# Index projections on inputs without the first norm's factor, in a hybrid attention decoder step on one NeuronCore

## The chip, the cores and the metric

One core of one Trainium2 chip. The metric is the device time of one execution in microseconds; a kernel's time is the median of its runs. TensorE multiplies matrices, VectorE (DVE) and ScalarE (ACT) do elementwise work, GpSimd (POOL) and SyncE (SP) here mostly issue DMAs. All data is float32.

## What is computed

One step of a two-layer decoder trunk for a prompt of 512 tokens and 8 × 8 sample tokens (T = 576 columns, model width 1024 = 8 chunks of 128 rows), with caches in pages of 128 keys, 16 pages for each of 8 samples. Only the start of layer 0 matters here:

```python
def rms_norm(x, g, eps=NORM_EPS):
    y = xf * lax.rsqrt(jnp.mean(xf * xf, axis=-1, keepdims=True) + eps)
    return (y * g.astype(jnp.float32)).astype(x.dtype)
# layer 0
h = rms_norm(x, p['norm_mix_pre'][layer])
a_q, a_k, a_v, i_q, i_k, i_w, b_q, b_k, b_v = split_cols(h @ w_in, AB_SECTIONS)
i_q = rope(i_q.reshape(bsz, t, IDX_HEADS, IDX_DIM), pos)
i_k = rope(i_k.reshape(bsz, t, 1, IDX_DIM), pos).reshape(bsz, t, IDX_DIM)
logits = jnp.einsum('bthd,bsd->bths', q_idx, k_idx) * IDX_DIM ** -0.5
score = jnp.einsum('bth,bths->bts', w_idx, jax.nn.relu(logits))
_, sel = lax.top_k(score, n_sel)
```

So an indexer scores all keys, and each query attends to the keys with the highest scores. After it come sparse attention, stick-breaking attention, an MLP, and layer 1 with differential attention and another MLP.

## The kernel before

Every engine has one program, and the engines wait for each other by semaphores. Activations lie transposed, features on partitions and the 576 tokens along the row. A *product* is one output block of 128 features: 8 chunks of weights times two halves of 288 tokens, which the trace shows as 32 matmuls of 288 columns (line 601). Weights stream through a ring of four blocks of 512 KB (`wring`), asked for by GpSimd; block g may be asked for when product g − 4 is done. Products alternate between the PSUM areas `ps[0]` and `ps[1]`, so product j waits until ScalarE has copied product j − 2 out (`dense_out`).

**The start.** SyncE loads constants, gains, the page table and the inputs `xs` in four DMAs (line 483). For each chunk k, ScalarE squares it (line 1316) and TensorE sums the squares over features with a matrix of ones (line 572, `first_stats`). ScalarE makes the factor `rstd` from the sum by a logarithm and an exponential (lines 1318 and 1320). VectorE multiplies each chunk by gain and factor into `hs` (line 1783, `pre_norm`), and the products read `hs`.

**The index products.** The first five products (N_I = 5) are the index keys with the head weights, and four blocks of index queries. Between them TensorE rotates the block before (line 769), which needs ScalarE's copy (line 1487); VectorE puts the rotation together with cosine and sine (lines 2047 to 2056). After product 2 the head weights `iw_t` are transposed (lines 841 and 842). All rotations write to `ps[2]`, so each waits until VectorE has read the one before.

**The pages of index keys.** 8 samples × 16 pages of 32 KB, each asked for alone by `load_index_keys` (line 427) after its number is read from the page table. `load_index_keys(eng, p, s, h, sem)` asks for 8 pages; p is the pair of samples, s the one of the pair, h the half. SyncE asks for s = 0 of all four pairs, GpSimd for s = 1 of pairs 0 and 1 ahead of the weight blocks 4 and later, ScalarE for s = 1 of pairs 2 and 3, eight pages before product 0's copy and eight behind each of the copies of products 0, 1 and 2. After its pages SyncE asks for the value weights (line 492) and the first cache pages (line 441).

**The score units.** A handwritten order sets TensorE and ScalarE:

```python
ORDER_I = "P0 P1 P2 S0 P3 P4 P5 S1 P6 P7 P8 S2 P9 P10 N S3 P11".split()
```

P units score prompt queries (TensorE line 803, ScalarE line 1461, VectorE line 2006 adds them up by head); an S unit scores a pair of samples against all its pages (TensorE line 819, ScalarE line 1466) and waits for these pages; N is for new keys. Two buffers between ScalarE and VectorE let ScalarE's unit k start when VectorE has done unit k − 2. Then TensorE adds up the samples' scores (line 863), VectorE copies them (line 2078) and searches the top-k threshold (lines 2092 to 2111), and TensorE goes on with the 13 other products of layer 0, which read the same `hs`.

Of the kernel before, what the change touches and what calls it, by code (L numbers as in the profile page):

```python
# [135 lines left out]
def trunk(nc, x_t, weights, w_v_ab, gains, subln, lambdas, const, pages, kidx, kv_ab, kv_c,  # L136
          y_t, ak_t, ik_t, bk_t, v_ab, ck_t, v_c):
    with ExitStack() as ctx:
# [92 lines left out]
        sq0_ready, sq0_used = sem("sq0_ready"), sem("sq0_used")  # L231
        wv_landed = sem("wv_landed")
# [21 lines left out]
        kidx_landed_pool = [sem(f"kidx_landed_pool{p}") for p in range(2)]  # L254
# [7 lines left out]
        iw_a, iw_b = sem("iw_a"), sem("iw_b")  # L262
# [97 lines left out]
        iw_t = sqs[0:8, 1]  # L360
        assert ti + 768 + 2 * IW + NS <= RNG0
# [115 lines left out]
        def _(sp):  # L477
# [33 lines left out]
        def _(pool):  # L511
# [54 lines left out]
        def _(pe):  # L566
            def first_stats():

                for k in range(KD):
                    pe.wait_ge(sq0_ready, k + 1)  # L570
                    for h in range(2):
                        mm = pe.matmul(ps[3][:, h * 512:h * 512 + TH], C["ones"], sqs[:, k % 2, h * TH:(h + 1) * TH],
                                       start=(k == 0), stop=(k == KD - 1))
                    mm.then_inc(sq0_used, 1)
# [185 lines left out]
            def rotate(o0, r0, src):  # L760

                def rot(j, jstat, static):
# [3 lines left out]
                    if not static or r0 + jstat >= 2:  # L766
                        pe.wait_ge(rope_done, j + (r0 - 1))
                    for h in range(2):
                        mm = pe.matmul(ps[2][:, h * 512:h * 512 + TH], C["rot"],
# [36 lines left out]
            def i_sample(p):  # L806
# [5 lines left out]
                pe.wait_ge(kidx_landed[p], 16 * (PAGES if p < 2 else 2 * PAGES))  # L812
                if p < 2:
                    pe.wait_ge(kidx_landed_pool[p], 16 * PAGES)
# [74 lines left out]

            dense(G_AB + N_I, O_AB + N_I, N_AB - N_I, hs, peel=N_AB - N_I, after=rotate_a)  # L890
# [404 lines left out]
        def _(act):  # L1295
# [13 lines left out]
            def first_norm():  # L1309
# [7 lines left out]
                act.wait_ge(sq0_used, KD)  # L1317
# [461 lines left out]
        def _(dve):  # L1779
# [295 lines left out]
            for k in range(len(UNITS_I)):  # L2075
                i_prompt(k)
# [579 lines left out]
```

## Time and profile before

| | us |
|---|---|
| runs | 1924.98, 1927.48, 1932.12 |
| median of the runs | 1927.48 |
| the profiled execution | 1928.48 |
| its span, first to last instruction | 1926.7 |

| engine | busy us | share |
|---|---|---|
| TensorE, matmuls | 1773.7 | 92% |
| VectorE | 1054.6 | 55% |
| ScalarE | 445.5 | 23% |
| GpSimd | 270.3 | 14% |

The mean granted TensorE clock is 0.967 of full speed. Times in rows of the trace count from the start of the span. A timeline row gives start, duration from the first to the end of the last instruction merged into it, engine, line, operation, output and inputs with shapes, how many, and in brackets the engine's idle time before and what released it. A name ending in q (SPq, ACTq) is that engine's queue of instructions, where DMAs are issued.

### The profile page before, as it was taken

How to read it: one execution, taken by the hardware profiler on the slowest of the kernel's cores; microseconds unless marked ns; L12 is line 12 of the kernel's file. 1: busy time of each engine (PE TensorE's matmuls, PEld its weight loads, DVE VectorE, ACT ScalarE, POOL GpSimd, SP SyncE). 2: the span in 40 equal slices, each digit the busy share in tenths (PEclk: the TensorE clock that was granted, in tenths of full speed). 3: DMA queues.
4: the chain of work that ended last, by engine and by line, in shares of the span. 5: the costliest groups of instructions: out<-in, count | busy, mean ns of one | idle time of the engine just before them, and what ended most of it. 6: DMA issues, size and time to landing. Idle time of an engine off the chain costs nothing.

```text
span 1926.7 us, 30904 instructions
## 1 busy us (share of the span) xinstructions
PE 1773.7 (92%) x10602; PEld 1284.6 (67%) x10602; DVE 1054.6 (55%) x2070; ACT 445.5 (23%) x847; POOL 270.3 (14%) x486
## 2 busy tenths in 40 slices
PE   7899987888789999999999999788899999999997
PEld 5465733544567777777777777455576777777775
DVE  2479987778702655554222666677614655552324
ACT  2310125566502311010000300454514110100001
POOL 3001411322110000000000011343200000000000
PEclk9999987999889999999999999899999999999998
DMA  5331163988741112121212223999611121212122
GB/s 179 119 130 63 48 221 140 370 300 302 263 176 66 66 66 88 66 88 66 88 71 82 88 99 120 330 369 386 257 50 60 66 87 66 87 66 87 71 83 71
DMA packets 97166, 264.98 MB, mean 138 GB/s; under 512 B 13761, under 2 KB 22210, under 8 KB 96514
## 3 DMA queue, kind: packets, MB, share of 16 engines
q0 software_dynamic: 47136, 169.90, 23.8%
q1 hardware_dynamic: 45602, 86.73, 12.9%
q10 hardware_dynamic: 4288, 6.51, 1.0%
q8 instruction: 84, 1.38, 0.3%
q14 instruction: 56, 0.46, 0.1%
HBM read 255.27 MB, written 7.82 MB: 137 GB/s over the span
## 4 chain that ended last, share of the span: by engine, by line
PE 70%; DVE 13%; DMA 6%; issue 4%; ACT 3%; DVEq 2%; ACTq 1%; SPq 1%; POOLq 0%; POOL 0%
PE ps L671 43%; PE ps L601 6%; DVE arena L2101 5%; PE ps L1090 5%; DMA arena<-in_kv_c 4%; PE ps L616 3%; DMA arena<-in_kv_ab 2%; PE ps L981 1%; PE ps L1024 1%; DVE xs L1815 1%; DVE arena L1813 1%; PE ps L940 1%; PE ps L903 1%; PE ps L995 1%; PE ps L1205 1%
## 5 line engine op out<-in xcount | busy, mean ns | idle before, releaser
L671 PE MATMUL ps<-arena,wring 128*128 128x288 f32 x1248 | 318.0, 406 | 0.0
L671 PE MATMUL ps<-arena 128*128 128x288 f32 x1216 | 310.6, 406 | 0.0
L671 PEld LDWEIGHTS ps<-arena,wring 128*128 128x128 f32 x1248 | 237.1, 190 | 65.5
L671 PEld LDWEIGHTS ps<-arena 128*128 128x128 f32 x1216 | 231.0, 190 | 63.8
L517 POOL DMA_DIRECT2D wring<-in_weights x174 | 92.3, 531 | 1159.6 <-PE ps L671 741.4
L601 PE MATMUL ps<-hs,wring 128*128 128x288 f32 x960 | 240.8, 413 | 5.8 <-DVE hs L1783 2.6
L601 PEld LDWEIGHTS ps<-hs,wring 128*128 128x128 f32 x960 | 185.4, 194 | 59.3 <-issue 7.3
L671 PE MATMUL ps<-hs,wring 128*128 128x288 f32 x736 | 188.6, 406 | 0.0
L671 PEld LDWEIGHTS ps<-hs,wring 128*128 128x128 f32 x736 | 139.8, 190 | 38.6
L441 POOL DMA_DIRECT2D arena<-in_kv_ab x128 | 69.3, 542 | 293.3 <-PE ps L981 157.7
L1847 DVE TENSOR_TENSOR arena<-wring 128x512 f32<-128x512 f32 x60 | 41.2, 687 | 111.5 <-PE ps L671 111.2
L616 PE MATMUL ps<-hs,wring 128*128 128x288 f32 x320 | 84.6, 420 | 11.2 <-ACT hs L1334 11.2
L2101 DVE TENSOR_SCALAR_CACHE_REDUCE arena<-arena,isel 128x1088 f32<-128x1088 f32 (+1 forms) x124 | 91.4, 793 | 4.6 <-issue 2.1
L1398 ACT ACTIVATE arena<-ps 128x288 f32<-128x288 f32 x30 | 12.3, 410 | 338.7 <-PE ps L671 338.7
L472 POOL DMA_DIRECT2D arena<-in_kv_c x128 | 68.8, 537 | 119.0 <-PE ps L1205 55.9
L616 PEld LDWEIGHTS ps<-hs,wring 128*128 128x128 f32 x320 | 61.9, 196 | 32.9 <-ACT hs L1334 14.4
L1857 DVE TENSOR_TENSOR arena<-wring,arena 128x512 f32<-128x512 f32 x60 | 41.3, 688 | 74.8 <-PE ps L671 74.5
L1413 ACT ACTIVATE arena<-ps 128x288 f32<-128x288 f32 x8 | 3.3, 410 | 301.8 <-PE ps L671 301.8
L1890 DVE TENSOR_TENSOR arena<-arena,ps 128x288 f32<-128x288 f32 x30 | 13.6, 454 | 98.0 <-PE ps L671 98.0
L671 PE MATMUL ps<-hs,arena 128*128 128x288 f32 x240 | 63.1, 406 | 0.0
L1878 DVE SCALAR_TENSOR_TENSOR arena<-arena,norm 128x1152 f32<-128x1152 f32 x32 | 43.1, 1357 | 31.7 <-ACT arena L1398 24.6
L671 PEld LDWEIGHTS ps<-hs,arena 128*128 128x128 f32 x240 | 45.6, 190 | 12.6
(347 smaller groups left out, 2508.6 us busy)
## 6 DMA issues: line engine op xcount, KB each, us to landing
wring<-in_weights POOLq DMA_DIRECT2D x178, 512.0 KB, 3.6
arena<-in_kv_ab SPq DMA_DIRECT2D x128, 320.0 KB, 5.1
arena<-in_kv_ab POOLq DMA_DIRECT2D x128, 320.0 KB, 6.5
arena<-in_kv_c SPq DMA_DIRECT2D x128, 256.0 KB, 7.6
arena<-in_kv_c POOLq DMA_DIRECT2D x128, 256.0 KB, 6.2
arena<-in_w_v_ab SPq DMA_DIRECT2D x1, 2560.0 KB, 9.8
xs<-in_x_t SPq DMA_DIRECT2D x4, 576.0 KB, 6.8
out_y_t<-xs SPq DMA_DIRECT2D x8, 288.0 KB, 2.3
```

The source lines that it names most:

```text
L441: eng.dma_start(kv_ring[:, slot, pp * width:(pp + 1) * width], source[v, ds(page, 1)].rearrange("o p x -> (o p) x")).then_inc(kv_landed[sl ...
L472: eng.dma_start(kvc_ring[:, n % KVC, pp * 512:(pp + 1) * 512], kv_c[v, ds(page, 1)].rearrange("o p x -> (o p) x")).then_inc(kvc_landed[n % ...
L517: pool.dma_start(wring[:, slot], src.rearrange("p (k m) -> p k m", k=KD)).then_inc(w_landed[slot], 16)
L601: mm = pe.matmul(out[:, h * 512:h * 512 + TH], wring[:, slot, k], inp[:, b * KD + k, h * TH:(h + 1) * TH], start=(b == 0 and k == 0), stop ...
L616: mm = pe.matmul(ps[o % 2][:, h * 512:h * 512 + TH], wring[:, slot, k], thalf(inp[:, b * KD + k], h), start=(b == 0 and k == 0), stop=(b = ...
L671: mm = pe.matmul(banks[:, which], w[:, k], y[:, k], start=(start and k == 0), stop=(stop and k == 3))
L903: mm = pe.matmul(ps[0][:, s * 512:s * 512 + w], qk[rows, qc_, i * P:(i + 1) * P], qk[rows, kc_, 0:w], start=True, stop=(t < UNITS_A))
L1090: mm = pe.matmul(banks[:, which], w[:, k], y[:, k], start=(k == 0), stop=(k == 3))
L1847: dve.tensor_tensor(s_1, second[:, 0:4], second[:, 4:8], ALU.add).then_inc(w_sums, 1)
L1857: dve.tensor_tensor(s_4, wring[:, g % RING, 4:8], s_2, ALU.subtract).then_inc(w_sums, 1)
L1878: dve.scalar_tensor_tensor(u, u, 0.0, rstd[:, 0:T].unsqueeze(1).broadcast_to([P, 2, T]), ALU.max, ALU.mult).then_inc(scaled, 1)
L2101: dve.tensor_scalar(junk[j], flip[j], held.bitcast(F32)[:, j:j + 1], None, ALU.is_ge, ALU.add, accum_out=cnt[:, j:j + 1])
```

## The change

The products no longer wait for the norm's factor. VectorE writes gain × input into `hs` as each input lands, and adds up ScalarE's squares; TensorE sums the result over features in two matmuls, behind product 0. The factor goes into VectorE's copies of the cosine and sine tables and into the head weights. The later products' inputs are multiplied by the factor in place, in three batches between score units. The last index rotation goes to `ps[3]`. Pages are shared out anew: SyncE 56, GpSimd 48 (some behind weight blocks), ScalarE 24, all behind its copies. The arithmetic of layer 1's lambda moves from the start to behind the score units.

```diff
             sp.wait_ge(ptab_landed, 16)
-            for p in range(NB // 2):
+            for p in range(NB // 2 - 1):
                 for h in range(2):
                     load_index_keys(sp, p, 0, h, kidx_landed[p])
+            load_index_keys(sp, 3, 1, 1, kidx_landed[3])
             sp.dma_start(wv, w_v_ab).then_inc(wv_landed, 16)
...
             pool.wait_ge(ptab_landed, 16)
-            for p, h in ((0, 0), (0, 1), (1, 0), (1, 1)):
-                load_index_keys(pool, p, 1, h, kidx_landed_pool[p])
-            stream(RING, N_I + AT_V + RING + 1)
+            load_index_keys(pool, 0, 1, 0, kidx_landed_pool[0])
+            load_index_keys(pool, 0, 1, 1, kidx_landed_pool[0])
+            stream(RING, RING + 2)
+            load_index_keys(pool, 1, 1, 0, kidx_landed_pool[1])
+            stream(RING + 2, RING + 4)
+            load_index_keys(pool, 1, 1, 1, kidx_landed_pool[1])
+            load_index_keys(pool, 3, 0, 0, kidx_landed_pool[2])
+            load_index_keys(pool, 3, 0, 1, kidx_landed_pool[2])
+            stream(RING + 4, N_I + AT_V + RING + 1)
...
             def first_stats():
-                for k in range(KD):
-                    pe.wait_ge(sq0_ready, k + 1)
-                    for h in range(2):
-                        mm = pe.matmul(ps[3][:, h * 512:h * 512 + TH], C["ones"], sqs[:, k % 2, h * TH:(h + 1) * TH],
-                                       start=(k == 0), stop=(k == KD - 1))
-                    mm.then_inc(sq0_used, 1)
+                pe.wait_ge(acc0_ready, 1)
+                for h in range(2):
+                    mm = pe.matmul(ps[3][:, h * 512:h * 512 + TH], C["ones"], acc[:, h * TH:(h + 1) * TH], start=True, stop=True)
+                mm.then_inc(stat0_done, 1)
...
-                    if not static or r0 + jstat >= 2:
+                    if j == N_I:
+                        pe.wait_ge(iw_read, 1)
+                    elif not static or r0 + jstat >= 2:
                         pe.wait_ge(rope_done, j + (r0 - 1))
...
-            first_stats()
             rotate_i = rotate(O_AB, 0, qk)
             def after_i(j, jstat, static):
+                if j == 0:
+                    first_stats()
...
                 if j == 2:
-                    pe.wait_ge(iw_b, 1)
+                    pe.wait_ge(iw_c, 1)
...
+            pe.wait_ge(hs_scaled, KD)
             dense(G_AB + N_I, O_AB + N_I, N_AB - N_I, hs, peel=N_AB - N_I, after=rotate_a)
...
-            first_norm()
-            act.wait_ge(loads, 48)
-            act.wait_ge(lam_sum, 1)
-            act.activation(small[:, 12:14], small[:, 10:12], ACT.Exp).then_inc(lam_exp, 1)
-            act.wait_ge(ptab_landed, 16)
-            load_index_keys(act, 2, 1, 0, kidx_landed[2])
+            first_squares()
             for j in range(N_I):
...
+                if j == 0:
+                    first_factor()
+                    act.wait_ge(ptab_landed, 16)
                 if j < 3:
-                    load_index_keys(act, 2 + (j + 1) // 2, 1, (j + 1) % 2, kidx_landed[2 + (j + 1) // 2])
-                if j == 3:
-                    act.wait_ge(rope_done, 1)
-                    act.dma_start(ik_t, qk[0:64, IK, :]).then_inc(ik_stored, 16)
+                    load_index_keys(act, 2 + j // 2, 1, j % 2, kidx_landed[2 + j // 2])
+            act.wait_ge(lam_sum, 1)
+            act.activation(small[:, 12:14], small[:, 10:12], ACT.Exp).then_inc(lam_exp, 1)
+            act.wait_ge(rope_done, 1)
+            act.dma_start(ik_t, qk[0:64, IK, :]).then_inc(ik_stored, 16)
...
-            def pre_norm(ni):
-                dve.wait_ge(rstd_ready, 1)
+            def first_inputs():
                 for k in range(KD):
-                    dve.scalar_tensor_tensor(hs[:, k], xs[:, k], gain[:, ni * 8 + k:ni * 8 + k + 1], rstd[:, 0:T],
-                                             ALU.mult, ALU.mult).then_inc(h_ready, 1)
+                    if k % 2 == 0:
+                        dve.wait_ge(x_landed[k // 2], 16)
+                    dve.tensor_scalar(hs[:, k], xs[:, k], gain[:, k:k + 1], None, ALU.mult).then_inc(h_ready, 1)
+                    dve.wait_ge(sq0_ready, k + 1)
+                    if k == 0:
+                        dve.tensor_copy(acc, sqs[:, 0]).then_inc(sq0_used, 1)
+                    else:
+                        dve.tensor_tensor(acc, acc, sqs[:, k % 2], ALU.add).then_inc(sq0_used, 1)
+                    dve.drain()
+                dve.sem_inc(acc0_ready, 1)
...
+            dve.wait_ge(rstd_ready, 1)
+            for scaled_t, name in ((cos0, "cos"), (sin0, "sin")):
+                dve.tensor_tensor(scaled_t, C[name], rstd0, ALU.mult)
+            dve.wait_ge(iw_b, 1)
+            dve.tensor_tensor(iw_t, iw_t, rstd0[0:8], ALU.mult).then_inc(iw_c, 1)
+            dve.drain()
...
+            dve.wait_ge(w_used, G_AB + N_I)
             for k in range(len(UNITS_I)):
                 i_prompt(k)
+                for c in {2: (0, 1, 2), 5: (3, 4, 5), 8: (6, 7)}.get(k, ()):
+                    dve.tensor_tensor(hs[:, c], hs[:, c], rstd0, ALU.mult).then_inc(hs_scaled, 1)
+            dve.wait_ge(lam_exp, 1)
+            dve.tensor_tensor(lam, small[:, 12:13], small[:, 13:14], ALU.subtract)
...
```

## Rows read from the trace of the kernel before

**Rows 1.** The page: the chain that ended last, shares by engine.
```profile
PE 70%; DVE 13%; DMA 6%; issue 4%; ACT 3%; DVEq 2%; ACTq 1%; SPq 1%; POOLq 0%; POOL 0%
```

**Rows 2.** The chain of waits to 106 us: start us, us, what.
```profile
2.23 5.27 DMA xs<-in_x_t
...
8.41 10.46 PE ps L572 x32
...
41.04 9.06 PE ps L601 x32
50.11 0.97 PE ps L769 x4
51.69 7.96 PE ps L601 x32
...
60.62 7.76 PE ps L601 x32
...
101.05 3.96 PE ps L863 x48
```

**Rows 3.** Groups by line, 106.5 to 260 us: the search.
```profile
L2101 DVE TENSOR_SCALAR_CACHE_REDUCE arena<-arena,isel 128x1088 f32<-128x1088 f32 (+1 forms) x124 | 91.4, 793 | 4.6 <-issue 2.1
```

**Rows 4.** The timeline from 10 to 40 us.
```profile
10.68 0.53 POOL L530 DMA_DIRECT2D wring<-in_weights  x1 [8.57 <-DMA xs<-in_x_t]
...
19.70 0.68 ACT L1320 ACTIVATE norm<-norm 128x576 f32<-128x576 f32 x1
...
21.47 15.76 PE L601 MATMUL ps<-hs,wring 128*128 128x288 f32 x64 [2.62 <-DVE hs L1783]
...
37.99 0.64 ACT L1486 ACTIVATE norm<-ps 8x576 f32<-8x576 f32 x1 [10.53 <-PE ps L601]
...
39.45 1.59 PE L769 MATMUL ps<-arena,cst 128*128 128x288 f32 x4 [2.22 <-ACT arena L1487]
```

**Rows 5.** Busy times by stretch; the third number from the end is the granted clock.
```profile
41.00:45.00 4.00, 4.00 (x13) 2.96 (x12) 2.64 (x4) 0.00 (x0) 1.60 (x4) 0.68 0.28 82
```

**Rows 6.** Groups by line and shape, VectorE, 105 to 115 us.
```profile
L2132 DVE TENSOR_SCALAR arena<-arena 128x512 f32<-128x512 f32 x1 | 0.5, 481 | 0.0
```

**Rows 7.** Groups by shape, TensorE, 8.4 to 12.6 us, then 16.6 to 18.9.
```profile
L572 PE MATMUL ps<-norm,cst 128*128 128x288 f32 x9 | 4.6, 696 | 8.4 <-ACT norm L1316 8.4
...
L572 PE MATMUL ps<-norm,cst 128*128 128x288 f32 x9 | 2.5, 418 | 0.0
```

**Rows 8.** DMA issues, KB, us to landing: 10.7 to 10.9, then 84 to 92.1.
```profile
wring<-in_weights POOLq DMA_DIRECT2D x1, 512.0 KB, 7.5
...
arena<-in_kidx SPq DMA_DIRECT2D x7, 32.0 KB, 1.9
```

**Rows 9.** The timeline: ScalarE's first eight page issues.
```profile
28.18 9.76 ACTq L427 DMA_DIRECT2D arena<-in_kidx  x8
```

**Rows 10.** The timeline: the last rotation and VectorE's last step of it.
```profile
71.79 1.21 PE L769 MATMUL ps<-arena,cst 128*128 128x288 f32 x4 [2.44 <-DVE arena L2055]
...
74.53 0.76 DVE L2055 TENSOR_TENSOR arena<-arena,norm 128x576 f32<-128x576 f32 x1
```

**Rows 11.** The timeline of the score units, 83 to 104 us.
```profile
83.32 4.12 DVE L2006 SCALAR_TENSOR_TENSOR arena<-norm,arena 128x256 f32<-128x256 f32 x6 [1.83 <-ACT norm L1461]
...
96.72 1.95 PE L819 MATMUL ps<-arena 64*64 64x512 f32 x16
...
101.70 1.58 DVE L2006 SCALAR_TENSOR_TENSOR arena<-norm,arena 128x512 f32<-128x512 f32 x2 [4.48 <-ACT norm L1461]
```

**Rows 12.** SyncE's page issues in the timeline, then GpSimd's in the groups by line.
```profile
12.70 79.36 SPq L427 DMA_DIRECT2D arena<-in_kidx  x64
...
L427 POOL DMA_DIRECT2D arena<-in_kidx x32 | 16.6, 517 | 20.7 <-issue 20.7
```

**Rows 13.** VectorE's copies in the timeline, then the page issued beside them, landing.
```profile
31.96 0.64 DVE L2044 COPY arena<-cst 128x128 f32<-128x128 f32 x4
...
arena<-in_kidx POOLq DMA_DIRECT2D x1, 32.0 KB, 2.3
```

More of the change, by code:

```diff
@@ L231, in trunk @@
         sq0_ready, sq0_used = sem("sq0_ready"), sem("sq0_used")
+        acc0_ready, stat0_done, hs_scaled = sem("acc0_ready"), sem("stat0_done"), sem("hs_scaled")
         wv_landed = sem("wv_landed")
@@ L253, in trunk @@
         kidx_landed = [sem(f"kidx_landed{p}") for p in range(NB // 2)]
-        kidx_landed_pool = [sem(f"kidx_landed_pool{p}") for p in range(2)]
+        kidx_landed_pool = [sem(f"kidx_landed_pool{p}") for p in range(3)]
         kv_landed = [sem(f"kv_landed{i}") for i in range(KVR)]
@@ L360, in trunk @@
         iw_t = sqs[0:8, 1]
+        rstd0, cos0, sin0 = (vt[:, t, 0:T] for t in range(3))
         assert ti + 768 + 2 * IW + NS <= RNG0
@@ L1316, in first_norm, with first_factor @@
                     act.activation(sqs[:, k % 2], xs[:, k], ACT.Square).then_inc(sq0_ready, 1)
-                act.wait_ge(sq0_used, KD)
-                act.activation(two(rstd[:, 0:T]), halves(ps[3]), ACT.Ln, bias=eps, scale=1.0 / D)
+            def first_factor():
+                act.wait_ge(ready0, 1)
+                act.wait_ge(stat0_done, 1)
+                act.activation(two(rstd0), halves(ps[3]), ACT.Ln, bias=eps, scale=1.0 / D)
                 act.drain()
-                act.activation(rstd[:, 0:T], rstd[:, 0:T], ACT.Exp, scale=-0.5).then_inc(rstd_ready, 1)
+                act.activation(rstd0, rstd0, ACT.Exp, scale=-0.5).then_inc(rstd_ready, 1)
             def factor(c, h):
@@ L2017, in _ @@
             dve.wait_ge(loads0, 32)
-            pre_norm(0)
+            first_inputs()
             dve.wait_ge(loads, 48)
@@ L2027, in _ @@
             dve.sem_inc(lam_sum, 1)
-            dve.wait_ge(lam_exp, 1)
-            dve.tensor_tensor(lam, small[:, 12:13], small[:, 13:14], ALU.subtract)
-            dve.tensor_scalar(small[:, 9:10], small[:, 8:9], 1.0 - LAMBDA_INIT, None, ALU.mult)
-            dve.drain()
-            dve.tensor_scalar(lam, lam, LAMBDA_INIT, None, ALU.add)
-            dve.drain()
-            dve.tensor_scalar(small[:, 3:4], lam, -1.0, None, ALU.mult)
-            dve.scalar_tensor_tensor(wrow[:, 0:1], C["coef"][:, 1:2], lam, C["coef"][:, 0:1], ALU.mult, ALU.add)
             dve.memset(vt[64:128, 4, :], 0.0)
@@ L2044, in _ @@
                 dve.tensor_copy(pen_p[:, OFF[i] + i * P:OFF[i] + (i + 1) * P], C["tri"])
+            dve.wait_ge(rstd_ready, 1)
[4 more added lines that the diff above has]
+            dve.drain()
             for j in range(N_I):
                 dve.wait_ge(rot_done, j + 1)
-                dve.tensor_tensor(two(rope_t), halves(ps[2]), two(C["sin"]), ALU.mult)
-                dve.tensor_tensor(qk[:, j], qk[:, j], C["cos"], ALU.mult)
+                dve.tensor_tensor(two(rope_t), halves(ps[3 if j == N_I - 1 else 2]), two(sin0), ALU.mult)
+                dve.tensor_tensor(qk[:, j], qk[:, j], cos0, ALU.mult)
                 dve.drain()
@@ L2074, in _ @@
             dve.sem_inc(i_staged, 1)
+            dve.wait_ge(w_used, G_AB + N_I)
             for k in range(len(UNITS_I)):
                 i_prompt(k)
+                for c in {2: (0, 1, 2), 5: (3, 4, 5), 8: (6, 7)}.get(k, ()):
+                    dve.tensor_tensor(hs[:, c], hs[:, c], rstd0, ALU.mult).then_inc(hs_scaled, 1)
+            dve.wait_ge(lam_exp, 1)
+            dve.tensor_tensor(lam, small[:, 12:13], small[:, 13:14], ALU.subtract)
+            dve.tensor_scalar(small[:, 9:10], small[:, 8:9], 1.0 - LAMBDA_INIT, None, ALU.mult)
+            dve.drain()
+            dve.tensor_scalar(lam, lam, LAMBDA_INIT, None, ALU.add)
+            dve.drain()
+            dve.tensor_scalar(small[:, 3:4], lam, -1.0, None, ALU.mult)
+            dve.scalar_tensor_tensor(wrow[:, 0:1], C["coef"][:, 1:2], lam, C["coef"][:, 0:1], ALU.mult, ALU.add)
             dve.wait_ge(i_add, NB // 2)
```

16 lines of the change are left out of this document (8 added, 8 removed).

## The prediction

> **What bounds the kernel now.** I read the page first: the profiled execution took 1928.48 us around a span of 1926.7 (1.78 us lie outside), 1.0 us above the median of the runs, 1927.48. The chain that ended last is 70% TensorE, with 13% VectorE and little DMA [rows 1]. All of the change lies in the first 105 us, so I read that stretch in the chain of waits in order of time [rows 2]: inputs land at 7.5; TensorE sums squares from 8.41 to 18.87; the first weight product can only start behind ScalarE's logarithm and exponential; then weight products 2 to 4, the rotations, four batches of sampled scores (L819), and at 105.0 the sum that feeds the top-k search. VectorE's search passes (124 of them, 91 us) follow at once [rows 3]. So what is saved before 105 should appear in full at the end: the later waits are for events that move with it.
>
> The timeline [rows 4] shows three losses in this stretch. First, the factor is ready only at 20.4 and the first product starts at 21.47. Second, products 0 and 1 end at 37.23, but ScalarE, busy asking for pages, copies product 0 out only from 37.99; TensorE idles 2.2 us. Third, product 2 then takes 9.06 instead of 7.96 [rows 2], since the granted clock is 0.68 for a while after that gap [rows 5].
>
> **Start, without the norm's factor.** VectorE now multiplies input k by its gain as soon as it lands and adds ScalarE's square to an accumulator. A one-input operation of 512 columns takes 0.48, so about 0.54 at 576; a two-input one takes 0.76 [rows 6, 10]. One input costs about 1.25 with its drain (0.54, of which 0.1 overlaps, 0.76, and under 0.1). From 7.5 the first input is ready at 8.1, the last at 16.9, the sum of squares at 17.7.
>
> TensorE's clock matters here. The 32 matmuls of the old statistics have the shape and number of one product. Their first nine take 4.6, 0.51 each, the last nine 2.5 with waits between them [rows 7]: the lower level (1.2 GHz) and then the full one (2.4), though the page's clock column shows full speed from the start. All 32 took 10.46 [rows 2]. I give product 0 the same 10.5: from 8.1 to 18.6. At the lower level an input is four matmuls, 2.1; VectorE's 1.25 per input keeps ahead of that, so TensorE is fed without a gap until the clock rises, as it was before. The new statistics are four matmuls, 1.0: 19.6. Product 1 needs the second weight block, asked for at 10.68 and 7.5 under way, so there at 18.2 [rows 8]. It takes 7.9 and ends at 27.5 where it ended at 37.2: **9.7 gained**.
>
> **ScalarE and the pages.** ScalarE copies product 0 out from 18.7 to 20.0 and makes the factor by 21.4 (two activations of 0.7 [rows 4]). Then it issues eight pages, 9.8 at the slowest [rows 9], so copies of products 1, 2, 3 end at 31.9, 42.4, 52.8. TensorE needs them at 36.4, 46.0, 54.8 (1.0 for a rotation [rows 2], 7.9 for a product; between products 2 and 3 also transposes, 0.6 from the gap 51.08 to 51.69). The least cover is 2.0. So the 2.2 stall and the slow product vanish; products 2, 3, 4 end at 36.4, 46.0, 54.8 against 50.1, 59.65, 68.38: **3.9 more** at product 4. If this cover is gone these 3.9 stay lost. The moved exponential of lambda and the rotated keys' store follow the last copy at 55.5: at most an activation, 0.7, and an issue, 1.2, done by 57.4; the first score unit needs ScalarE near 60.6.
>
> The factor goes into cosine and sine: two operations of 0.76, one more on the head weights. VectorE comes to them after its clearing work, which ended with the copies at 32.6 [rows 13] and now starts some 5 to 9 earlier, its inputs done at 17.7 and no longer behind the factor. At the late end, 27.6, they are done at 29.9 and the first rotation's VectorE work (2.3) at 32.2; TensorE needs it at 36.4. Cost nothing, cover 4; the head weights, which TensorE newly waits for, are needed at 37.4.
>
> **Last rotation.** It waited 2.44 for VectorE [rows 10] because it used the same bank. In the other bank it runs at 55.8, and VectorE goes from one to the next: about 58.2, 60.5, where it ended at 75.29. Another **1.2**. To here 75.3 − 60.5 = 14.8.
>
> **Scaling the later inputs.** Eight operations of 0.76 stand in three batches (2.3, 2.3, 1.5) between score units. VectorE's idle time there is 1.83 in a typical cycle [rows 11]; the cycle is set by TensorE and ScalarE, which use VectorE's result only two units later. The half microsecond over is absorbed. I take 0; at worst all that exceeds the idle time, about 1.1, and a gain is excluded since nothing is removed there. TensorE's new wait for all eight is met with the third batch, before the fourth sampled one. The lambda arithmetic moved behind them is five operations on one column, each well under the 0.48 of 512 [rows 6]; the 1.7 from VectorE's last unit, 103.3, to the sum at 105.0 covers it.
>
> **Pages.** The change's own words say that SyncE asks for more pages; by the diff it asks for 56, not 64, ScalarE 24 for 32, GpSimd 48 for 32. SyncE's 64 took 79.36 from 12.70, so 1.25 each [rows 12]; its 56th starts at 12.70 + 55 × 1.25 = 81.5 and lands 1.9 later [rows 8], at **83.4**. The fourth batch, which needs it, would start at 96.72 [rows 11] − 14.8 = 81.9. So the pages are late next: 1.5 lost. GpSimd's pages cost (16.6 + 20.7)/32 = 1.17 [rows 12]. Its first 16 end near 32.6 and the fifth weight block follows, far ahead of 47. Its last 24 are queued behind the eighth weight block, which waits for product 3 (46.0): 46.6 + 24 × 1.17 = 74.7, landed by 77, 5 before need. Block 8 behind them is needed only in the next stage. SyncE's value weights and first cache pages also move ahead.
>
> **Sum.** 9.7 + 3.9 + 1.2 − 1.5 = **13.3**; 1928.48 − 13.3 = 1915.2 for such an execution, 1914.2 for the median. Ends of what the trace does not show: scaling not absorbed 1.1; page pace of 1.2 instead of 1.25, gating gone, +1.5; product 0 wholly at the lower level, 32 × 0.51 = 16.4, 5.9 later, of which 1.5 is absorbed: 4.4.
>
> GpSimd asks for weights and pages while VectorE runs the new work. VectorE's four one-input copies from 31.96 to 32.6 lie over a GpSimd page asked for in that time; it landed after 2.3, 0.4 more than SyncE's [rows 8, 13]. I take no loss. The Trainium skill's page "SBUF — State Buffer", section "SBUF: two separate sides", says that GpSimd cannot write the descriptors of its DMAs while VectorE runs such a two-port operation. By that rule the eight new one-input operations beside weight block 1 would hold it back; by the row they would not, and the sums would be 11.4 and 13.3.
>
> **Rivals.**
> - *GpSimd's second weight block is late.* If all one-input work of the start, eight of 0.54 and the first copy of 0.5, 4.8, is added to its 18.2, product 1 starts 3.4 late, 1.5 of it absorbed: 1916.1. The copies over GpSimd's page speak against it. 6%.
> - *ScalarE's page issue still stalls TensorE*: 3.9 back, pages then in time: 14.8 − 3.9 = 10.9, 1916.6. It needs ScalarE 2.0 to 4.6 later. 6%.
> - *Pages do not gate*: 14.8, 1912.7. SyncE's pace must fall to 1.22 or less. 12%.
> - *Product 0 stays at the lower clock*: 13.3 − 4.4 = 8.9, 1918.6. For it: VectorE paces the inputs, and any gap could put the rise off. Against: VectorE keeps ahead of the slow level, as worked out. 7%.
> - *The gain is swallowed later.* The edits may act as said, but the cache pages' landings (chain, DMA 6% [rows 1]) could hold the stages behind the search; 1924 to 1928. Against: those loads start on slots freed by TensorE, which also come earlier. 10%.
> - *Slower: TensorE's clock falls for the whole row of products*, its place being products 0 to 4. At the lower level a product costs 32 × 0.51 = 16.4, so 8.4 more than 7.96. Five of them: 42 − 13.3, 1956. It decides from 1.6 products on for no gain and 2.7 for slower by over 0.5%. The gap before product 2 shows that the clock can fall; but TensorE here has almost no gap from 8 to 56. 5%.
>
> **How the numbers follow.** Forecast with its small bounds 54%, with pages early 12, second block late 6, ScalarE 6: faster by over 0.5% (9.6 us, about what a measurement of this kernel can tell from no change) 78%. Cold product 0 and swallowed gain: within 0.5%, 17%. Slower 5%. The range runs from 14.8 with the 2.5 by which the lowest run lies under the median, rounded to 1910.0, to the cold product, 1918.6, with 1.9 of the 4.6 by which the highest run lies above the median: 1920.5. It leaves out the last two rivals and the rarer ends.
>
> **What would show it.** Right: the first product starts near 8 and ends near 18.6; four statistics matmuls near 19; no ScalarE-caused gap before product 2; the last rotation beside VectorE's fourth; rotations finished near 60.5; VectorE's scaling in its idle time; the fourth batch of sampled scores starting at 83 to 84, released by a SyncE page; search starting near 92, all later landmarks earlier by the same 13. Wrong: products at 0.5 per matmul after 14, product 1 waiting for weights, VectorE's scaling holding score units, or a search start that is early while the end is not.

## The result, and the profile after

The changed kernel takes **1909.07 us**, the median of 4 runs (1905.45 to 1912.42), against 1927.56 of the 4 runs of before beside them (1924.98 to 1932.12): ratio 0.9904, 95% interval 0.9889 to 0.992. It is 18.5 us faster; 13.3 was forecast, and the time lies 0.9 us below the low end of the range. Three repetitions of the same kernel, shown further down, gave 15.1, 15.3 and 12.3, so part of the excess of this first set is the spread between sets. The profiled execution took 1912.42 us, 3.4 above its own median, around a span of 1910.6.

The page of the changed kernel: busy time of TensorE (one row of part 1), and the chain that ended last, by engine, which answers to [rows 1].

```profile
PE 1764.5 (92%) x10574; PEld 1279.1 (67%) x10574; DVE 1065.3 (56%) x2089; ACT 445.3 (23%) x847; POOL 280.2 (15%) x502
...
PE 71%; DVE 14%; DMA 5%; issue 3%; ACT 3%; DVEq 2%; ACTq 1%; SPq 0%; POOLq 0%; POOL 0%
```

What bounds the kernel is the same. TensorE runs 10574 instructions where it ran 10602: the 32 of the old statistics are 4 now. (One matmul of this kernel is two instructions in the trace.)

The chain of waits of the changed kernel to 95 us (start us, us, what), which answers to [rows 2]:

```profile
8.05 10.72 PE ps L608 x32
18.77 0.97 PE ps L580 x4
19.74 7.76 PE ps L608 x32
27.50 0.97 PE ps L778 x4
28.47 7.76 PE ps L608 x32
36.23 0.97 PE ps L778 x4
...
37.81 7.96 PE ps L608 x32
...
46.74 7.76 PE ps L608 x32
...
75.18 2.00 PE ps L828 x16
...
83.89 3.78 PE ps L828 x16
...
89.93 3.96 PE ps L873 x48
...
93.91 1.23 DVE arena L2108
```

Product 0 starts at 8.05 and ends at 18.77, then come the statistics and products 1 to 4 without a gap: the 9.06 of product 2 [rows 2] is 7.76 now. The last row shown is VectorE's copy of the sums, with which the search begins: 93.9, where it was 105.0.

The timeline of the changed kernel (start us, us, engine line operation, idle time before it and what ended it), which answers to [rows 4, 9 to 12]:

```profile
21.75 9.31 ACTq L429 DMA_DIRECT2D arena<-in_kidx  x8
31.11 0.65 ACT L1496 ACTIVATE arena<-ps 128x576 f32<-128x576 f32 x1 [9.60 <-issue]
...
54.34 2.14 PE L778 MATMUL ps<-arena,cst 128*128 128x288 f32 x8
...
59.35 0.76 DVE L2073 TENSOR_TENSOR arena<-arena,norm 128x576 f32<-128x576 f32 x1
...
66.48 2.10 DVE L2097 TENSOR_TENSOR hs<-hs,arena 128x576 f32<-128x576 f32 x3
...
82.39 0.59 SPq L495 DMA_DIRECT2D arena<-in_w_v_ab  x1
83.89 3.69 PE L828 MATMUL ps<-arena 64*64 64x512 f32 x16 [2.21 <-issue]
```

ScalarE's second copy ends at 31.76 (31.9 was worked out), in time. The last two rotations run as one row of 8 at 54.34, and VectorE ends them at 60.11. The first batch of the scaling of later inputs (66.48, 2.10) takes the place of VectorE's idle time of 1.83 [rows 11]. SyncE ends its page issue by 82.39; the fourth batch of sampled scores, which needs the last page, waits 2.21 and starts at 83.89. (The profile names no releaser, only "issue"; that it is the page is shown by pages_early below.) Then it takes 3.69 in the timeline (3.78 in the chain), where the third batch took 2.00 and the same batch before took 1.95 [rows 11].

Busy time by stretch around that wait, changed kernel (the third number from the end is the granted clock), as [rows 5]:

```profile
78.00:81.00 3.00, 1.65 (x16) 1.32 (x12) 2.76 (x6) 2.33 (x4) 0.00 (x0) 1.00 0.10 29
81.00:84.00 3.00, 0.80 (x11) 0.69 (x13) 1.54 (x3) 0.66 (x2) 0.00 (x0) 0.64 0.48 111
84.00:87.00 3.00, 3.00 (x16) 0.73 (x16) 0.00 (x0) 0.00 (x0) 0.00 (x0) 0.50 0.79 328
```

The batch behind the wait runs at a granted clock of 0.50, the 1.2 GHz level, after 2.2 us without a matmul. Whether the wait alone puts it there is taken up under act_16.

**Where the time came from.** Up to the search 11.1 us are gained (105.0 to 93.9). From there to the end of layer 0's attention the lead grows to 16.9 in these two profiled executions, and the spans differ by 16.1. So two things had to be explained: why the index stage gave 11.1 and not 13.3, and where the rest came from. For the second, a first reading was of TensorE's pauses. These are the waits of TensorE in layer 0's attention, 263.9 to 565.8 us of the kernel before, whose releaser is "issue", that is, nothing that the profile shows (us in total, times, longest):

```profile
PE ps L940 <- issue: 5.1, 2, 2.6
PE ps L909 <- issue: 2.1, 1, 2.1
PE ps L903 <- issue: 1.9, 1, 1.9
PE ps L927 <- issue: 1.7, 1, 1.7
PE ps L995 <- issue: 1.1, 1, 1.1
```

They come to 11.9 us in 6 pauses, and the changed kernel has none over 0.3 us in that stage:

```profile
PE ps L940 <- ACT arena L1589: 4.8, 3, 3.2
PE ps L940 <- ACT wring L1603: 2.2, 1, 2.2
...
PE ps L1035 <- issue: 0.2, 1, 0.2
```

That is the list of its waits in the last part of the stage, 481.5 to 548.9. Since the change makes TensorE's program shorter, one theory was that the pauses depend on how many instructions stand ahead of the attention; the rival, that the stage only varies from execution to execution.

### The profile page after: what moved, and what is told of

It is laid out like the page before. It is cut to its first block, busy times and chain, and to the rows that moved or that the text cites. A ratio compares the mean times of both kernels' runs of the same rounds, so it can differ in the third digit from the quotient of the medians.

```text
span 1910.6 us, 30853 instructions
## 1 busy us (share of the span) xinstructions
PE 1764.5 (92%) x10574; PEld 1279.1 (67%) x10574; DVE 1065.3 (56%) x2089; ACT 445.3 (23%) x847; POOL 280.2 (15%) x502
## 4 chain that ended last, share of the span: by engine, by line
PE 71%; DVE 14%; DMA 5%; issue 3%; ACT 3%; DVEq 2%; ACTq 1%; SPq 0%; POOLq 0%; POOL 0%
PE ps L678 44%; PE ps L608 7%; DVE arena L2131 5%; PE ps L1101 5%; DMA arena<-in_kv_c 3%; PE ps L623 3%; DMA arena<-in_kv_ab 2%; PE ps L992 1%; PE ps L1216 1%; DVE xs L1836 1%; DVE arena L1834 1%; PE ps L1006 1%; PE ps L1035 1%; DVE arena L2312 1%; PE ps L1115 1%
## 5 line engine op out<-in xcount | busy, mean ns | idle before, releaser
L1413 ACT ACTIVATE arena<-ps 128x288 f32<-128x288 f32 x30 | 12.3, 411 | 338.7 <-PE ps L678 338.7
L678 PEld LDWEIGHTS ps<-hs,arena 128*128 128x128 f32 x240 | 45.6, 190 | 12.6
```

Of the source, the lines that this page charges most:

```text
L678: mm = pe.matmul(banks[:, which], w[:, k], y[:, k], start=(start and k == 0), stop=(stop and k == 3))
```

## The experiments

The search start and the extra are read from one profiled execution of each run. The search starts at 105.0 in the profiled execution of before. The **extra** is how much more than its search start a run leads that execution by at the mark, the first L1350 activation of ScalarE behind the attention (565.8 there), worked out from values rounded to tenths. **Pauses** are those of "issue" over 0.9 us in the attention. Medians and ratios are of all runs.

```
run                    median   ratio to before [95%]      search  extra  pauses, us
before (profiled)                                           105.0    0.0    11.9 in 6
before_again          1928.43   1.0014 [1.0003, 1.0026]    103.5    5.6     6.6 in 3
after                 1909.07   0.9904 [0.9889, 0.992]      93.9    5.8     0
after_again           1910.81   0.9923 [0.9905, 0.9942]     93.5    7.0     0
after_third           1911.72   0.9924 [0.9901, 0.9948]     94.2    7.5     0
after_fourth          1913.82   0.9938 [0.9922, 0.9954]     93.9    5.6     0
pages_early           1907.46   0.9899 [0.9879, 0.9919]     90.2    4.8     0
pages_early_2         1909.08   0.9912 [0.9894, 0.9929]     90.3    4.8     0
sp_64                 1919.32   0.9961 [0.9943, 0.998]     103.3    6.7     1.5 in 1
act_16                1919.79   0.9968 [0.9955, 0.9982]    100.3    7.9     0
after_pe_longer       1915.72   0.9946 [0.9926, 0.9966]     93.9    2.3     8.7 in 5
after_pe_longer_2     1913.64   0.9939 [0.9916, 0.9962]     94.1    1.0     7.9 in 4
after_pe_half         1916.05   0.9942 [0.9921, 0.9962]     93.8   -0.7     1.2 in 1
after_pe_half_2       1914.66   0.9929 [0.9908, 0.995]      94.2    1.7     2.5 in 2
after_pe_28           1914.86   0.993  [0.9911, 0.9949]     98.8    4.1     4.0 in 2
after_pe_28_late      1922.24   0.9967 [0.9951, 0.9983]     94.3     -      0
before_pe_longer      1928.91   0.9999 [0.9983, 1.0014]    105.0   -1.1     3.3 in 1
before_pe_shorter     1920.84   0.9967 [0.9948, 0.9987]    103.5   -0.9     0
before_pe_shorter_2   1923.63   0.9994 [0.9978, 1.0009]    103.5    7.3     0
before_pe_shorter_3   1922.57   0.9981 [0.9968, 0.9994]    103.2    3.8     0
```

### Both kernels again

Edit: none. The later sets were taken in five groups, which the expectations name calls, each with runs of before beside it; these had medians of 1925.89, 1926.86, 1925.61, 1927.01 and 1926.16.

> The changed kernel itself, unchanged, for a second profile and a narrower ratio. Both theories: search starts at 93.9 +- 0.5. Theory A (what the later attention stages gave beyond the 11 us of the index stage is a lasting property of the changed kernel): ratio 0.990 +- 0.001, and between the search and the end of layer 0's attention the lead over the kernel before grows again from 11 to about 16. Theory B (it was chance of page landings in few runs): the ratio moves up to 0.993 or 0.994, 13 us, and the lead does not grow in the same places.

> The kernel before itself, unchanged: how far two sets of runs and two profiles of one program lie apart. Theory A: ratio 1.000 within 0.001 and the same landmarks within 1 us up to 570 us. Theory B: landmarks behind the search wander by 3 us or more between two profiles of the same program.

> The changed kernel, unchanged, as the level of this call. Both theories: 1909 to 1911 us, search start 93.5 to 93.9. Pauses theory: under 1.5 us of pauses in layer 0's attention.

> The changed kernel, unchanged: 1909 to 1912 us, search start 93.5 to 94.2. Both theories alike.

Four sets of the changed kernel gained 18.5, 15.1, 15.3 and 12.3 us, 15.3 on average; two sets of the kernel before in one group lie 2.5 apart. Its second profiled execution also started the search 1.5 earlier, had half the pauses and reached the mark 7.1 earlier, so the 1 us of before_again's Theory A did not hold. after_fourth, 1913.82, lies outside the 1909 to 1912 that was expected. So a single set tells the gain to some 3 us, and one profiled execution tells even less of the attention.

### Pages asked for earlier

SyncE's last four pages of those that gate the fourth batch go to GpSimd, which asks for them ahead of the eighth weight block:

```
-            load_index_keys(sp, 3, 1, 1, kidx_landed[3])
+            load_index_keys(sp, 3, 1, 1, kidx_landed[3], 0, 4)
...
-            stream(RING + 2, RING + 4)
+            stream(RING + 2, RING + 3)
...
-            stream(RING + 4, N_I + AT_V + RING + 1)
+            load_index_keys(pool, 3, 1, 1, kidx_landed_pool[2], 4, 8)
+            stream(RING + 3, N_I + AT_V + RING + 1)
```

TensorE's two waits count the pages accordingly.

> Changed kernel, but four of SyncE's last eight pages go to GpSimd, which asks for its last pages ahead of the eighth weight block. The fourth sampled batch should not wait: it starts at 81.7 +- 0.5 instead of 83.9, and at the full clock (2.0 instead of 3.8). Theory A (the wait for pages costs 2.2 of idle time and, through the clock, 1.8 more): search starts at 90.0, 3.9 earlier, and the time falls to about 1905. Rival: the clock drops there anyway, search at 91.8, 1907. Second rival: later stages wait for their own page landings and take it back: 1909.

> The kernel pages_early once more, for a second profile and a tighter time. If the page wait is what the index stage lost: search starts at 90.2 again, 3.5 before the changed kernel's, and the time is 1907 +- 1.5. Rival (the first result was chance): 1910 like the changed kernel.

The timeline of TensorE in pages_early:

```profile
79.99 2.00 PE L836 MATMUL ps<-arena 128*128 128x64 f32 x16 [1.35 <-ACT norm L1477]
81.92 1.95 PE L829 MATMUL ps<-arena 64*64 64x512 f32 x16
...
86.25 3.86 PE L874 MATMUL ps<-arena 128*32 128x512 f32 x48 [1.32 <-ACT arena L1482]
```

The fourth batch follows at once and takes 1.95. This gives back both halves of the loss, the wait itself and the slow batch: 3.7 us of search start (93.9 to 90.2). In the group that held both kernels the search starts 3.3 earlier (93.5 to 90.2) and the median is 3.35 lower (1910.81 to 1907.46). That agrees with a gain that reaches the end, but the difference is no larger than the spread between sets, and the second set, 1909.08, missed the 1907 ± 1.5 that was expected. The two runs have two of the three lowest ratios of the table; this version is the fastest measured here, though its intervals overlap with those of the changed kernel.

### SyncE's 64 pages again

SyncE asks for 64 pages, GpSimd for 40, ScalarE for 24; the rest of the change stays:

```
-            for p in range(NB // 2 - 1):
+            for p in range(NB // 2):
...
-            load_index_keys(sp, 3, 1, 1, kidx_landed[3])
...
-            load_index_keys(pool, 3, 0, 0, kidx_landed_pool[2])
-            load_index_keys(pool, 3, 0, 1, kidx_landed_pool[2])
+            load_index_keys(pool, 3, 1, 1, kidx_landed_pool[2])
```

> Changed kernel, but SyncE asks for 64 pages as before (GpSimd 40, ScalarE 24). The fourth batch then waits until about 93.5, the search starts near 103.5, 1.5 earlier than in the kernel before. Theory A (the later stages' extra lead is a property of the changed program): 1927.5 - 1.5 - 6 = 1920. Theory B (everything behind moves one for one): 1926. Either way it shows that without the new sharing of pages the other edits are worth little.

Its timeline:

```profile
91.59 0.59 SPq L494 DMA_DIRECT2D arena<-in_w_v_ab  x1
...
93.25 3.69 PE L826 MATMUL ps<-arena 64*64 64x512 f32 x16 [11.22 <-issue]
```

With SyncE's 64 pages as they were, all the early starts end in one wait of 11.22 us, and the search starts at 103.3. The moved pages are thus a condition of the index stage's gain, not a term of it. Against after_again of the same group the search is 9.8 later and the time 8.5 longer: the shift carries to the end almost in full. But against before_again of the same group the search is only 0.2 earlier and the time is 9.1 lower (intervals 0.9943 to 0.998 and 1.0003 to 1.0026); against the 20 other runs of before in that group the time is 6.6 lower. So some gain behind the search is real, and it doesn't hang on the earlier search.

### ScalarE's pages bunched

ScalarE asks for 16 pages behind product 0's copy and 8 behind product 1's, instead of eight behind each of the first three:

```
-                if j < 3:
-                    load_index_keys(act, 2 + j // 2, 1, j % 2, kidx_landed[2 + j // 2])
+                    load_index_keys(act, 2, 1, 0, kidx_landed[2])
+                if j < 2:
+                    load_index_keys(act, 2 + j, 1, 1 - j, kidx_landed[2 + j])
```

> Changed kernel, but ScalarE asks for 16 pages behind product 0's copy and 8 behind product 1's, instead of 8 behind each of three: its copy of product 1 then ends near 41 instead of 31.8, while TensorE wants it at 36.2. If the prediction's term for ScalarE's page issue is right (a stall and the lower clock after it): TensorE idles near 4.8 from 36.2, product 2 or 3 behind it runs partly at the lower clock (about 1.1 more), the index score units start some 6 later; the page wait of 2 then falls away, so the search starts at 95 to 96, 1.5 to 2.5 later than in the changed kernel. Rival (copies have slack): nothing moves.

The timeline of TensorE, and two stretches of busy times:

```profile
27.81 7.92 PE L608 MATMUL ps<-hs,wring 128*128 128x288 f32 x32
40.74 2.29 PE L778 MATMUL ps<-arena,cst 128*128 128x288 f32 x4 [5.00 <-ACT arena L1496]
...
44.00 10.56 PE L608 MATMUL ps<-hs,wring 128*128 128x288 f32 x32
...
90.47 3.44 PE L828 MATMUL ps<-arena 64*64 64x512 f32 x16
```

```profile
39.00:45.00 6.00, 4.26 (x12) 2.94 (x13) 1.86 (x3) 0.65 (x1) 2.11 (x4) 0.50 0.52 137
45.00:55.00 10.00, 10.00 (x34) 7.47 (x33) 0.32 (x1) 1.05 (x2) 0.13 (x1) 0.79 0.20 61
```

This brings back the old stall in a larger form: TensorE waits 5.0 for ScalarE's copy, the next rotation takes 2.29 instead of 0.97 and the next product 10.49 in the chain instead of 7.76, at granted clocks of 0.50 and 0.79. The search starts 6.4 later than in the changed kernel, and the ratio is higher by 0.0030 to 0.0064 than in its four sets (6 to 12 us). The search starts at 100.3 where 95 to 96 was expected: 5.0 of wait, 1.3 on the rotation and 2.7 on the product make 9.0, and of the changed kernel's loss at the last page only the wait of 2.2 comes back, which leaves 6.8 (6.4 measured). The fourth batch (90.47) still takes 3.44, although it no longer waits for pages. The forecast's own statement, that page issues in the wrong place on ScalarE cost a stall and a slow product, is shown.

The slow fourth batch was not foreseen here, and it bears on the page wait. In the ten profiles in which this batch waits 1.3 us or more it takes 3.64 to 3.69. In the ten in which it waits 0.2 or less it takes 1.95 in before, before_again, before_pe_longer and both of pages_early, but 3.36 to 3.64 in act_16, after_pe_28 and the three of before_pe_shorter. So the slow batch always goes with the wait, but comes without it too; what puts the clock down there in these five is open, and that the wait alone does so in the changed kernel is not shown.

### TensorE's program made longer or shorter

An idle matmul of 8 columns into a free bank, two instructions each, stands ahead of TensorE's first wait: 14 of them restore exactly the number of instructions that before has ahead of the attention, 7 restore half, 28 go as far beyond. The expectations of after_pe_half_2 ("a quarter") and after_pe_28 ("as long as before's") have these lengths wrong.

```
             pe.wait_ge(loads0, 32)
+            for _ in range(14):
+                pe.matmul(ps[3][:, 0:8], C["ones"], cst[:, 0:8], start=True, stop=True)
```

> Changed kernel, plus 14 matmuls of 8 columns on TensorE right after the first wait, whose results nothing reads: TensorE's program is as long again as before the change (28 traced matmuls more), and nothing else differs. They run while TensorE waits for inputs. Theory C (the unexplained pauses of TensorE in layer 0's attention, 7 to 12 us in the kernel before and none in the changed one, hang on where in its program TensorE's instructions are fetched, and went because the program became shorter): the pauses come back at the same program points, the search still starts near 93.9, and the time rises by 4 to 8, to 1914 to 1918. Theory D (they went with something else in the change, such as queues or data): no pauses, time 1909 to 1911.

> The changed kernel with TensorE's program as long as before's. Length theory: 4 us or more above the changed kernel of this call, its profile with pauses in the attention at the points of the earlier run, and the stretch from ScalarE's last exponential of the attention to the end of the stage at 70 to 71.5 us. Rival (spread): within 2 us of the changed kernel of this call.

> Changed kernel plus 7 idle matmuls of 8 columns on TensorE at the start: half the added length of after_pe_longer. Theory C (pauses hang on where in the program the fetches fall): pauses at other points or in other numbers than with 0 or 14, time anywhere from 1909 to 1916. Rival (the pauses in after_pe_longer came from the running of the idle matmuls, not from length): about half as much, evenly 1912, with the pauses at the same points.

> The run with 7 idle matmuls ahead of the first wait, again. It was 1916.05 with one pause of 1.2 us in its profile and a granted clock of 0.87 in the attention. Pauses theory: 7 matmuls shift the program by a quarter of 28, pauses between those of the changed kernel and those with 14, 1911 to 1916. Rival: within 2 us of the changed kernel of this call.

> The changed kernel with 28 idle 8-column matmuls ahead of TensorE's first wait, so that its program ahead of the attention is as long as before's. Search start 93.9 either way. Pauses theory: pauses of 6 to 12 us return at the program points at which the kernel before has them, and the time is 1914 to 1917. Rival (wandering clock only): as the changed kernel of this call, within 2 us.

The same 14 in the kernel before:

> Kernel before, plus the same 14 idle matmuls. Theory C: the pauses move to other points or vanish; the time changes by some us either way although the first 105 us stay as they are. Theory D: pauses at the same points, 1927 +- 2.

The kernel before with 14 matmuls fewer, so with the changed kernel's number; its first norm's sum takes the last chunk of squares alone:

```
+                    if k < KD - 1:
+                        pe.sem_inc(sq0_used, 1)
+                        continue
...
-                                       start=(k == 0), stop=(k == KD - 1))
+                                       start=True, stop=True)
```

> Kernel before, but the first norm's sum takes the last chunk of squares only (the factor is then of one chunk, so what is computed changes): TensorE's program is shorter by 14 matmuls, as in the changed kernel, and the order of the work stays. TensorE is colder when products start, so the search may start up to 6 us later. Theory C: no pauses over 1 us in layer 0's attention, and from the search's start to the end of that attention it takes 5 to 6 us less than in the kernel before. Theory D: pauses as in the kernel before.

> The kernel before_pe_shorter once more (sum of the last chunk of squares only). Its first profile had no pauses, yet took 302.9 from search to the end of layer 0's attention, at a granted clock of 0.87. If the pauses were the cause and that profile had only a low clock: again no pauses over 1 us, 294 to 298 in that stretch, and the time again 5 to 7 under the kernel before.

> The kernel before with the first norm's sum from the last chunk of squares alone, 28 TensorE instructions fewer, search start 1.5 earlier. Length theory: 5 us or more below before. Rival (spread): 1 to 2 us below before.

And 28 idle matmuls behind the attention, 14 on each side of the last selection step, in the changed kernel:

> The changed kernel with the same 28 idle matmuls behind the attention of layer 0, where TensorE waits 0.9 and 0.7 us. They cost at most 0.5 us there. Pauses theory: no pauses in the attention, time within 1.5 us of the changed kernel of this call, and 3 to 7 below after_pe_28. If any lengthening costs the same, wherever it stands, it is as slow as after_pe_28.

TensorE's waits of "issue" in the attention of after_pe_longer_2 (L953, L922, L1008 and L916 are L940, L909, L995 and L903 of before):

```profile
PE ps L953 <- issue: 2.8, 1, 2.8
PE ps L922 <- issue: 2.4, 1, 2.4
PE ps L1008 <- issue: 1.3, 1, 1.3
PE ps L916 <- issue: 1.3, 1, 1.3
```

**Shown: the pauses go with the length of TensorE's program.** At before's length the changed kernel has them again in both profiles, at the points of the program at which before has them; at half the difference there are fewer; 28 instructions beyond before's length they stand elsewhere, at L1034 and L1037 in after_pe_28 and at L1026, the same line of the kernel as L1037, in before_pe_longer; and the kernel before loses those over 0.9 us in three profiles of three when its program is as short. Of the twelve profiles with the changed kernel's number of instructions ahead of the attention (four of it, two of pages_early, sp_64, act_16, the late one, three of before_pe_shorter) one has a pause, 1.5 us. That the pauses are the fetching of instructions is an argument from this, and no row shows it.

**Not shown: that the extra gain is theirs.** For it: all eight profiles of the changed kernel and its page variants have an extra of 4.8 to 7.9, the four with 7 or 14 idle matmuls only -0.7 to 2.3, and their ratios average 0.9939 against 0.9922 of the changed kernel's four sets, 3.2 us. Against it: in the last group the two stood side by side at 1913.82 and 1913.64, where 4 us or more was expected; before_pe_shorter has no pauses and yet extras from -0.9 to 7.3, and its three sets, medians 6.0, 2.0 and 3.6 below before's, gain little beyond the 1.5 to 1.8 of its search start; and after_pe_28 has pauses and an extra of 4.1.

**Where the profiles part.** From the search start to the attention's first activation all twenty take 160.4 to 160.7 us (act_16 162.3), so the extra arises inside the attention. Its largest piece is the end of it, from ScalarE's last activation there (L1597 of before, at 536.48) to the mark. Leaving out after_pe_28_late, this takes 25.3 to 26.2 us in ten profiles and 28.9 to 30.1 in the other nine: before, before_pe_longer, before_pe_shorter, after_fourth, pages_early and the four with 7 or 14 idle matmuls. In these nine TensorE reaches the first weight product there later, 18.8 to 20.3 us after that activation against 16.8 to 17.6, and in all but pages_early that product starts at the lower clock. Its first 40 instructions in after, then in after_fourth:

```profile
540.27 9.94 PE L608 MATMUL ps<-hs,wring 128*128 128x288 f32 x40 [0.70 <-DVE hs L2345]
```

```profile
538.79 11.63 PE L608 MATMUL ps<-hs,wring 128*128 128x288 f32 x40 [0.70 <-DVE hs L2345]
```

Pauses do not decide this: after_fourth and before_pe_shorter have none and are among the nine long ones, before_again and after_pe_28 have some and are among the ten short ones. Of the extra of 5.8 between the profiles of before and after, 3.3 arise here (29.3 against 26.0); of the 5.2 by which the eight lead the four on average, 3.0. One profiled execution that falls into either group thus says little about pauses.

What goes with the length of the stage beside the pauses is the clock. These are busy times of fifths two to four of the last part of the attention, from the same ScalarE activation to the end of the stage, first in before_pe_shorter, then in before_pe_shorter_2, one and the same program:

```profile
508.20:522.40 14.20, 8.12 (x45) 6.74 (x42) 12.02 (x18) 7.93 (x9) 1.91 (x4) 0.58 0.62 236
522.40:536.70 14.30, 11.59 (x237) 8.98 (x236) 2.66 (x5) 2.67 (x5) 2.15 (x4) 0.94 0.39 120
536.70:550.90 14.20, 8.63 (x176) 7.66 (x180) 0.00 (x0) 0.00 (x0) 4.26 (x8) 0.54 1.00 385
```

```profile
505.10:518.10 13.00, 6.47 (x81) 4.86 (x70) 12.40 (x16) 8.40 (x9) 2.14 (x4) 0.74 0.82 314
518.10:531.00 12.90, 11.10 (x246) 9.23 (x244) 3.21 (x10) 2.88 (x5) 0.71 (x2) 1.00 0.25 72
531.00:544.00 13.00, 7.05 (x158) 5.51 (x154) 0.29 (x1) 0.28 (x1) 5.69 (x11) 0.74 1.02 393
```

Both have the clock lower in the stretches in which TensorE waits for ScalarE and for cache pages, the first at 0.58 and 0.54, the second at 0.74 and 0.74; the whole part takes 71.3 us in the first (from 493.9) and 64.9 in the second (from 492.1); 4.6 of the 6.4 between them lie in the end of the attention named above. What decides between the two is open.

Two of these edits were not as free as expected. In after_pe_28 the 56 instructions took 12.12 us, so that product 0 started at 15.50 instead of 8.05 and the search at 98.8. In after_pe_28_late they cost more than anything they were to tell, as the timeline of TensorE shows:

```profile
536.94 3.72 PE L1073 MATMUL ps<-cst 128*128 128x8 f32 x28
540.52 0.67 PE L1044 MATMUL ps<-cst,arena 128*128 128x64 f32 x2
540.98 1.06 PE L1046 MATMUL ps<-cst,arena 128*128 128x64 f32 x4
541.83 6.09 PE L1076 MATMUL ps<-cst 128*128 128x8 f32 x28
```

Until 536.9 that run leads as the changed kernel does (16.0 against 15.2 to 16.8 at the end of the attention's matmuls); behind it, it is 10 us late. Its median says nothing on the question.

## Why the prediction was wrong, and where it was right

- **Start, 9.7:** right. Product 0 ran from 8.05 to 18.77 (8.1 to 18.6 worked out) and product 1 from 19.74 to 27.50, which was forecast to the tenth. Its first 11 matmuls took 5.6 us, 0.51 each, the lower level, and VectorE kept it fed without a gap.
- **GpSimd's second weight block:** right to take no loss. Product 1 starts straight behind the statistics, at 18.77 + 0.97 = 19.74, so no wait for weights stands in the chain. The Trainium skill's "SBUF — State Buffer", section "SBUF: two separate sides", would have held back this block's descriptors beside VectorE's one-input work; that its price of 1.9 did not appear here is all that the run shows. The block landed 7.8 us after it was asked for at 10.42, against 7.5 in before.
- **ScalarE and the pages, 3.9:** right; products 2, 3, 4 end at 36.23, 45.77 and 54.50 (36.4, 46.0, 54.8), and act_16 shows what the term is made of.
- **Last rotation, 1.2:** right, 60.11 against 60.5.
- **Scaling later inputs, 0:** right within 0.2. VectorE has no idle time left there, but TensorE is ready for the fourth batch at 81.68; the old start, 96.72, less the 15.18 gained at the end of the rotations gives 81.54.
- **Pages, -1.5:** the mechanism was right and the size was off. The batch started at 83.89 (83.4), 0.5 later, and then took 3.78 instead of the 2.0 that was assumed without saying so: 1.8 more. 13.3 - 0.5 - 1.8 = 11.0, and 11.1 was measured. The text had itself read from [rows 5] that the clock falls after a gap of 2.2, and then made a gap of 1.5 and priced it as bare waiting. (act_16 and others show the batch slow without a wait too, so the 1.8 may not be the gap's alone.)
- **The step that failed:** "what is saved before 105 should appear in full at the end: the later waits are for events that move with it." It had a rival for a gain lost later, and none for a gain added later. Differences of the search start do carry over, as far as the spread of sets lets it be seen (sp_64 8.5 for 9.8, act_16 10.7 for 10.0 against pages_early_2 beside it), but the changed kernel gains more behind the search, 4.2 us on the average of the four sets (15.3 - 11.1), with 1.2 to 7.4 in the single ones. sp_64 shows that this doesn't come from the earlier search. TensorE's pauses, which the trace of before showed as "issue" and which were not read, go with the shorter program and may be a part of it; the end of the attention, with the first product behind it at one clock or the other, is another candidate. How much each has, and so the cause of the 4.2, is open.
- **The range:** its low end allowed 14.8 and 2.5 of spread. The first set lies 0.9 below it; the three repetitions, with gains of 15.1, 15.3 and 12.3, lie inside. A sum of 15.3 that is 11.1 + 4.2 comes near a forecast of 13.3 by two errors of opposite sign.

## What to carry to other kernels

Price every new wait of TensorE twice: the wait, and the work behind it at the lower clock, by a row that shows such work; here the second half, 1.8, was nearly as large as the first, 2.2. Then look whether such work is slow without the wait too, as it was in act_16. Before saying that a shift is carried to the end, read the later stages for idle time that no event ended, since an edit that only changes the number of instructions can move it. Where sets of one program differ by 3 to 5 us, repeat the set before looking for causes of a few us.

## What the runs showed of the hardware that was not expected

- After a wait of 2.21 us and after one of 11.22 us the same batch took the same 3.69 us, against 1.95 in pages_early without a wait; but in act_16 it took 3.44 without a wait.
- An idle matmul of 8 columns is not free: twice 28 instructions of them took 3.72 and 6.09 us behind the attention, 0.13 to 0.22 us each, where they were expected to cost 0.5 in all.
- TensorE can pause for 1 to 3 us where no wait that the profile shows ends, and whether it does went with 28 instructions more or fewer hundreds of us earlier: 4 to 6 pauses in the changed kernel at before's length and in the profile shown of before (3 in its second), none over 0.9 us in eleven of the twelve profiles that are 28 instructions shorter.
- From the start of the first weight product behind the attention to the mark it took 8.6 us in after and 10.3 in after_fourth, one and the same program.
